# A decoder layer on eight cores: the gated recurrence takes its chunks in pairs

## The diff under test

For chunks 0 to 5 of each half and pass, the square of the decay, its logarithm, the exponential that makes the root, and the product with the gated input are each one operation over two neighbouring chunks (768 columns in place of twice 384). The gates, the decays and the scans stay single, and so do chunks 6 and 7. The temporaries lie in other places, so that the two chunks of a pair are neighbours; gelu has three buffers instead of two; the silu that writes over some of them waits for other steps. All orders of turns and banks are new.

```diff
@@ BANK_TURNS and TURNS: every string is a new one; one line of each is shown
-    "012345454545402154014032531025410203452132041245130521302415325402121421323520215032041254021502154310512013524053245132405132054132504135"
...
+    "012345034531425301425315310452310520431504123504120123413135241501023023510210403524013520153023052040432503542043214352143512541034210535"
...
+JOINT = 6
@@ -306,11 +305,12 @@
         def flat(ap):
             return ap.rearrange("p c n -> p (c n)")
 
-        def mix_temps(rows, spare):
+        def mix_temps(rows, spare, third):
             m = Half()
-            m.tg, m.xc = rows[:, 0, :], rows[:, 6, :]
-            m.gl = [rows[:, 7, :], rows[:, 5, :]]
-            m.hs, m.u, m.a, m.s = [[spare[:, i, :], rows[:, 1 + i, :]] for i in range(4)]
+            m.tg, m.xc = rows[:, 0, :], rows[:, 7, :]
+            m.s2, m.a2, m.hs2, m.u2 = spare[:, 0:2, :], spare[:, 2:4, :], rows[:, 1:3, :], rows[:, 3:5, :]
+            m.hs, m.u, m.a, m.s = [[two[:, i, :] for i in range(2)] for two in (m.hs2, m.u2, m.a2, m.s2)]
+            m.gl = [rows[:, 5, :], rows[:, 6, :], third]
             return m
 
         def mkhalf(sid):
@@ -334,10 +334,10 @@
             big32 = flat(g.big[:])[:, 16 * W:22 * W].bitcast(F32).rearrange("p (c n) -> p c n", c=3)
             g.c = [g.yg[:, 4 + d, :] for d in range(4)] + [big32[:, d, :] for d in range(3)] + [g.TX[:, 0, :]]
             spare = flat(g.big[:])[:, 8 * W:16 * W].bitcast(F32).rearrange("p (c n) -> p c n", c=4)
-            g.mix = [mix_temps(g.TX, spare) for si in range(PASSES)]
+            g.mix = [mix_temps(g.TX, spare, g.Cp[1]) for si in range(PASSES)]
             if sid == "b":
                 narrow = flat(g.TX[:]).rearrange("p (c n) -> p c n", c=12)
-                g.mix[S_OUT] = mix_temps(narrow, narrow[:, 8:12, :])
+                g.mix[S_OUT] = mix_temps(narrow, narrow[:, 8:12, :], g.Cp[1])
             g.PT = [g.TX[:, 1 + i, :].bitcast(BF16).rearrange("p (m n) -> p m n", m=2) for i in range(2)]
             g.rinv = [g.TX[:, 3 + i, :] for i in range(2)]
             g.cq = [g.sd[:].bitcast(BF16).rearrange("p (i n) -> p i n", i=2), g.Cp[0][:].bitcast(BF16).rearrange("p (i n) -> p i n", i=2)]
@@ -916,9 +916,9 @@
                 yield
                 tables(GELU)
                 act.wait_ge(*pe_mix("z4", si, sid, c))
-                if c >= 2:
-                    act.wait_ge(*dve_mix("ylru", si, sid, c - 2))
-                act.activation(out=g.mix[si].gl[c % 2][:, :n], in_=ps[bank_of["z4", si, sid, c]][:, :n], func=AF.Gelu_apprx_tanh).then_inc(
+                if c >= 3:
+                    act.wait_ge(*dve_mix("ylru", si, sid, c - 3))
+                act.activation(out=g.mix[si].gl[c % 3][:, :n], in_=ps[bank_of["z4", si, sid, c]][:, :n], func=AF.Gelu_apprx_tanh).then_inc(
                     *act_mix.up("gelu", si, sid, c))
 
             def mix_back(si, g, c):
@@ -936,7 +936,7 @@
                 act.activation(out=g.mix[si].xc[:, :n], in_=ps[bank_of["cv4", si, sid, c]][:, :n], func=AF.Identity, bias=V("lru_conv_b", c),
                                scale=1.0).then_inc(*act_mix.up("xc", si, sid, c))
 
-            def mix_tail(si, g, c):
+            def gate_r(si, g, c):
                 sid = g.sid
                 n = n_in(sid, si, "mx")
                 yield
@@ -948,24 +948,51 @@
                     act.wait_ge(*dve_const("hb"))
                 act.activation(out=g.mix[si].hs[c % 2][:, :n], in_=ps[bank_of["lr", si, sid, c]][:, :n], func=AF.Tanh, bias=hb[:, 0, c:c + 1], scale=0.5).then_inc(
                     *act_mix.up("tr", si, sid, c))
+
+            def gate_i(si, g, c):
+                sid = g.sid
+                n = n_in(sid, si, "mx")
                 yield
                 tables(GELU, SILU)
                 act.wait_ge(*pe_mix("li", si, sid, c))
                 act.activation(out=g.mix[si].u[c % 2][:, :n], in_=ps[bank_of["li", si, sid, c]][:, :n], func=AF.Tanh, bias=hb[:, 1, c:c + 1], scale=0.5).then_inc(
                     *act_mix.up("ti", si, sid, c))
+
+            def decay(si, g, c):
+                sid = g.sid
+                n = n_in(sid, si, "mx")
                 yield
                 tables(LOGEXP)
                 act.wait_ge(*act_mix("tr", si, sid, c))
                 act.activation(out=g.mix[si].a[c % 2][:, :n], in_=g.mix[si].hs[c % 2][:, :n], func=AF.Exp, bias=cAh[:, c:c + 1], scale=cAh[:, c:c + 1]).then_inc(
                     *act_mix.up("a", si, sid, c))
+
+            def root(si, g, c, s):
+                sid = g.sid
                 yield
                 tables(LOGEXP)
                 act.wait_ge(*dve_mix("aa", si, sid, c))
-                act.activation(out=g.mix[si].s[c % 2][:, :n], in_=g.mix[si].s[c % 2][:, :n], func=AF.Ln, bias=oneb[:, :], scale=-1.0).then_inc(*act_mix.up("l1", si, sid, c))
+                act.activation(out=s, in_=s, func=AF.Ln, bias=oneb[:, :], scale=-1.0).then_inc(*act_mix.up("l1", si, sid, c))
                 yield
                 tables(LOGEXP)
                 act.wait_ge(*act_mix("l1", si, sid, c))
-                act.activation(out=g.mix[si].s[c % 2][:, :n], in_=g.mix[si].s[c % 2][:, :n], func=AF.Exp, scale=0.5).then_inc(*act_mix.up("s", si, sid, c))
+                act.activation(out=s, in_=s, func=AF.Exp, scale=0.5).then_inc(*act_mix.up("s", si, sid, c))
+
+            def mix_tail(si, g, c):
+                n = n_in(g.sid, si, "mx")
+                yield from gate_r(si, g, c)
+                yield from gate_i(si, g, c)
+                yield from decay(si, g, c)
+                yield from root(si, g, c, g.mix[si].s[c % 2][:, :n])
+
+            def mix_tail_pair(si, g, c):
+                n = n_in(g.sid, si, "mx")
+                for k in (c, c + 1):
+                    yield from gate_r(si, g, k)
+                    yield from gate_i(si, g, k)
+                yield from decay(si, g, c)
+                yield from decay(si, g, c + 1)
+                yield from root(si, g, c + 1, g.mix[si].s2[:, :, :n])
 
             def conv_square(si, g, c):
                 sid = g.sid
@@ -993,8 +1020,8 @@
                 for d in range(8):
                     yield
                     tables(SILU)
-                    if d == 0 and (si, sid) != (S_OUT, "b"):
-                        act.wait_ge(*dve_mix("ylru", si, sid, 6))
+                    if d % 2 == 0 and (si, sid) != (S_OUT, "b"):
+                        act.wait_ge(*dve_mix(("u2", "u2", "scan", "scan")[d // 2], si, sid, (6, 7, 6, 7)[d // 2]))
                     act.wait_ge(*pe_mix("back", si, sid, d))
                     act.activation(out=tokens_of(g.big[:, 8 + d, :n]), in_=in_tokens(ps[bank_of["conf", si, sid, d]][:, :n]), func=AF.Silu,
                                    bias=V("conf_ln_b", d), scale=V("conf_ln_g", d)).then_inc(*act_mix.up("conf", si, sid, d))
@@ -1080,7 +1107,10 @@
             def recurrence(g):
                 for si in range(PASSES):
                     for c in range(8):
-                        yield from mix_tail(si, g, c)
+                        if c >= JOINT:
+                            yield from mix_tail(si, g, c)
+                        elif c % 2 == 0:
+                            yield from mix_tail_pair(si, g, c)
 
             def norm_sums(g):
                 for si in range(PASSES):
@@ -1264,26 +1294,35 @@
                 dve.scalar_tensor_tensor(out=groups(g.c[c][:, :n]), in0=groups(ps[bank_of["cv", si, sid, c]][:, :n]), scalar=0.5,
                                          in1=P("conf_conv_b", c, n // 4), op0=ALU.mult, op1=ALU.add).then_inc(*dve_mix.up("cv", si, sid, c))
 
-            def mix_tail(si, g, c):
-                sid = g.sid
-                n, pr = n_in(sid, si, "mx"), PROMPT[sid][si]
+            def u_gated(si, g, c):
+                sid = g.sid
+                n = n_in(sid, si, "mx")
                 yield
                 dve.wait_ge(*act_mix("ti", si, sid, c))
                 dve.wait_ge(*act_mix("xc", si, sid, c))
                 dve.scalar_tensor_tensor(out=g.mix[si].u[c % 2][:, :n], in0=g.mix[si].u[c % 2][:, :n], scalar=1.0, in1=g.mix[si].xc[:, :n], op0=ALU.add, op1=ALU.mult).then_inc(
                     *dve_mix.up("u1", si, sid, c))
+
+            def squared_decay(si, g, c, first, a, s):
+                sid = g.sid
                 yield
                 dve.wait_ge(*act_mix("a", si, sid, c))
-                if c >= 2:
+                if first >= 2:
                     dve.wait_ge(*dve_mix("u2", si, sid, c - 2))
-                dve.tensor_tensor(out=g.mix[si].s[c % 2][:, :n], in0=g.mix[si].a[c % 2][:, :n], in1=g.mix[si].a[c % 2][:, :n], op=ALU.mult).then_inc(*dve_mix.up("aa", si, sid, c))
+                dve.tensor_tensor(out=s, in0=a, in1=a, op=ALU.mult).then_inc(*dve_mix.up("aa", si, sid, c))
+
+            def u_scaled(si, g, c, u, s):
+                sid = g.sid
                 yield
                 dve.wait_ge(*act_mix("s", si, sid, c))
```

(81 more changed lines are left out.)

## What the kernel has to compute

```python
def rg_lru(x, h0, w_a, b_a, w_x, b_x, lam):
    ...
    log_a = -LRU_C * r * jax.nn.softplus(-lam.astype(jnp.float32))
    a = jnp.exp(log_a)
    u = jnp.sqrt(-jnp.expm1(2.0 * log_a)) * (i * x.astype(jnp.float32))
    ... # h[t] = a[t] * h[t - 1] + u[t]

def token_mixer(h, conv4_buf, lru_h0, conv31_buf, p):
    z = h @ p['w_in']
    z_x, z_g, z_v, z_gate = jnp.split(z, [D_LRU, 2 * D_LRU, 2 * D_LRU + D_CONV], axis=-1)
    xc, new_conv4 = causal_dwconv(z_x, conv4_buf, p['lru_conv_w'], p['lru_conv_b'])
    lru, new_h = rg_lru(xc, lru_h0, p['lru_w_a'], p['lru_b_a'], p['lru_w_x'], p['lru_b_x'], p['lru_lambda'])
    y_lru = jax.nn.gelu(z_g) * lru
    glu = z_v * jax.nn.sigmoid(z_gate)
    c, new_conv31 = causal_dwconv(glu, conv31_buf, p['conf_conv_w'], p['conf_conv_b'])
    y_conf = jax.nn.silu(layernorm(c, p['conf_ln_g'], p['conf_ln_b']))
    out = jnp.concatenate([y_lru, y_conf], axis=-1) @ p['w_out']
    return out, new_conv4, new_h, new_conv31
```

## The kernel as it stood

| what | value |
|---|---|
| time, median of 3 runs | 1815.81 us (1812.81 to 2043.86) |
| the profiled execution's own time | 1809.72 us |
| its span on the slowest core | 1808.2 us |
| TensorE (PE) matmul, busy | 1736.2 us (96%) |
| ScalarE (ACT), busy | 930.3 us (51%) |
| VectorE (DVE), busy | 896.3 us (50%) |
| ScalarE's table loads | 137, 175.8 us |
| mean granted TensorE clock of the core | 0.989 |

### Profiler output for the unedited kernel

How to read it: one execution, slowest core, us unless ns; L and a number is a source line. 1 busy time by engine, 2 the same in 40 slices (tenths; PEclk the granted TensorE clock), 3 DMA queues, 4 the chain that set the end, 5 groups by cost and what they waited for, 6 DMA issues and landing times.

```text
span 1808.2 us, 41699 instructions; the slowest of 8 cores (1801.5 to 1808.2 us)
## 1 busy us (share of the span) xinstructions
PE 1736.2 (96%) x14657; PEld 1131.7 (63%) x14657; DVE 896.3 (50%) x2156; ACT 930.3 (51%) x1821; POOL 224.0 (12%) x427
## 2 busy tenths in 40 slices
PE   6999999899899999999979999999999998999998
PEld 3665666555577776677746666666666665555666
DVE  2221678875532252167876622252127688754215
ACT  3312577776642342268987721251236788774123
POOL 2010111101111111012100001011010110000100
PEclk9999999999899999999999999999999999999999
DMA  9995889937999999689967748496655996552743
GB/s 189 180 154 94 146 130 169 153 52 120 194 170 172 168 195 163 103 135 159 170 113 129 129 72 129 73 194 98 102 98 84 163 156 111 94 80 39 126 85 100
DMA packets 71066, 234.60 MB, mean 130 GB/s; under 512 B 8528, under 2 KB 14800, under 8 KB 70096
## 3 DMA queue, kind: packets, MB, share of 16 engines
q0 software_dynamic: 60528, 210.59, 72.2%
q1 hardware_dynamic: 10336, 21.32, 4.0%
HBM read 428.16 MB, written 13.38 MB: 244 GB/s over the span
## 4 chain that ended last, share of the span: by engine, by line
PE 89%; DVE 4%; issue 3%; ACT 3%; DMA 1%; DVEq 0%; POOL 0%; ACTq 0%; POOLq 0%
PE ps L463 56%; PE ps L541 16%; PE ps L645 4%; PE ps L602 3%; PE ps L472 2%; PE ps L489 2%; PE ps L506 1%; PE ps L589 1%; DMA TX_b<-x_in 1%; PE ps L578 1%; PE ps L607 1%; PE ps L619 0%; ACT L199 0%; DVE yg_a L1143 0%; PE ps L686 0%
## 5 line engine op out<-in xcount | busy, mean ns | idle before, releaser
L463 PE MATMUL ps<-yg_a,ring 128*128 128x384 bf16 x2976 | 517.3, 327 | 1.3 <-DMA ring<-wgu 1.3
L463 PE MATMUL ps<-yg_b,ring 128*128 128x384 bf16 (+1 forms) x2976 | 462.3, 308 | 0.8 <-ACT Cp_b L899 0.5
L463 PEld LDWEIGHTS ps<-yg_a,ring 128*128 128x128 bf16 x2976 | 289.8, 98 | 190.3 <-issue 5.4
L463 PEld LDWEIGHTS ps<-yg_b,ring 128*128 128x128 bf16 x2976 | 289.3, 98 | 144.6 <-issue 2.0
L899 ACT ACTIVATE Cp_b<-ps 128x384 f32<-128x384 f32 (+1 forms) x132 | 59.0, 455 | 243.3 <-PE ps L463 207.8
L1179 DVE TENSOR_TENSOR big_b<-Cp_b,ps 128x384 bf16<-128x384 f32 (+1 forms) x132 | 66.0, 507 | 230.2 <-PE ps L463 169.7
L1179 DVE TENSOR_TENSOR big_a<-Cp_a,ps 128x384 bf16<-128x384 f32 x132 | 72.0, 552 | 216.6 <-PE ps L463 159.0
L541 PE MATMUL ps<-big_a,ring 128*128 128x384 bf16 x1056 | 177.9, 326 | 0.0
L199 ACT ACT_TABLE_LOAD x137 | 175.8, 1283 | 3.5 <-PEq L254 1.1
L899 ACT ACTIVATE Cp_a<-ps 128x384 f32<-128x384 f32 x132 | 63.8, 490 | 205.9 <-PE ps L463 178.5
L541 PEld LDWEIGHTS ps<-big_a,ring 128*128 128x128 bf16 x1056 | 103.1, 98 | 66.7
(11 more groups left out here) (323 smaller groups left out, 2421.5 us busy)
## 6 DMA issues: line engine op xcount, KB each, us to landing
ring<-wgu POOLq DMA_DIRECT2D x132, 512.0 KB, 10.5
ring<-wd POOLq DMA_DIRECT2D x66, 512.0 KB, 7.2
ring<-win POOLq DMA_DIRECT2D x48, 512.0 KB, 10.4
ring<-taps POOLq DMA_DIRECT2D x48, 512.0 KB, 13.5
ring<-wout POOLq DMA_DIRECT2D x24, 512.0 KB, 9.4
ring<-kTs POOLq DMA_DIRECT2D x16, 512.0 KB, 12.0
ring<-vs POOLq DMA_DIRECT2D x16, 512.0 KB, 10.8
ring<-taps POOLq DMA_DIRECT2D x24, 256.0 KB, 10.5
```

Of the source, the lines that this page charges most:

```text
L463: ins = pe.matmul(out, l, m, start=(k == 0), stop=(k == n - 1))
```

## Timing with the edit

Change in run time: +0.25%.

The changed kernel is slower than the one before by a quarter of a per cent: the ratio is 1.0025, with a 95% interval of 1.0016 to 1.0035, which is 4.5 us of 1814.86. Ratio and interval are of the runs in which neither die had a lowered clock (1815.91 to 1820.66 us after the change), and the median of all 20 runs, 1879.63 us, holds many others and says nothing of the change.

The account below looks back on a forecast made before the run. TensorE was taken to bound the kernel (matmuls 1736.2 of 1808.2 us). A credit of 10 us of its idle time less 4 us for waiting gave net 6 us, from 1815 to about 1809 us, range 1797 to 1822.

Parts of the forecast that it names:

- stay within 2%: Whole kernel: time within 2% of the kernel before, chance 0.95; faster by over 2% 0.02, slower by over 2% 0.03.
- What bounds the kernel: Whole kernel: TensorE bounds it, with a matmul under way for 1736.2 of 1808.2 us.
- The work saved: Late part of each mixer: some 45 us of ScalarE work and a few us of VectorE work go.
- 10 us for joining logarithms and roots: ScalarE, 18 pairs: sparing about 0.27 us of fixed time twice per pair gives about 10 us.
- 35 us for table loads: ScalarE, mixers of three passes: 10 tails instead of 16 need 9 fewer loads of 1283 ns, 35 us in all.
- What the saving is worth: TensorE, late in the three mixers: a third of its 29.1 us idle time is credited, 10 us.
- What the waiting costs: Weights can't come much faster, and first chunk's scan waits for second's root, delaying buffers for next gates: 4 us together.
- 4 us back: Taken off the 10 us credit for DMA-limited weights and the first chunk's scan held until the second chunk's root.

## Afterwards

### Why the prediction was right or wrong

The prediction was 6 us faster, from 1815 to about 1809; measured was 4.5 us slower (ratio 1.0025, 1.0016 to 1.0035). The direction was wrong. That the time would stay within 2% came true by luck: a cost of 38 us and a gain of 33, neither of them foreseen at its size, nearly cancel.

**What bounds the kernel: right.** TensorE is busy 1736.2 us before and 1737.5 after; the whole difference is its idle time, 72.0 and 80.2 us on the slowest cores.

**The work saved: wrong in its larger term.** The prediction had 10 us for joining logarithms and roots, and 35 us for table loads. The first was of the right kind and too large. Two logarithms of 384 columns take 2 x 611 ns and a joint one 935, two roots 2 x 517 and 839, so 0.48 us per pair and 8.7 us in 18. Operations in a row overlap, though: one of 0.60 us at 1500.28 us has the next behind it at 1500.79. With the joint operations split in two again in the changed kernel, ScalarE's busy time rose by 5.3 us, mean of eight cores. The Trainium skill, page "ScalarE: Activation LUTs", section "What ACT_TABLE_LOAD costs", has the same fixed part: about 280 ns for an operation whose bias is a pointer, 186 ns for one without; the trace agrees, with durations 287 and 195 ns shorter per joining. The 35 us for table loads did not come: they went from 137 to 136, 1.3 us. The prediction took 24 of the 28 loads of a mixer as belonging to the gates, decays and roots of its chunks, and cut them in proportion. But a load is paid where the merged order of two halves, their gelus and those steps changes from one set of functions to the other, and the new order changes as often: 23, 22 and 26 loads while TensorE does the chunks of the three passes, for 20, 24 and 25 before. Even with pairs on the orders of before they only fell to 131. ScalarE's busy time fell by 8.3 us, not by 45.

The Trainium skill, in the same section of the page "ScalarE: Activation LUTs", counts about 2.66 us for a switch, the load of 1283 ns and a drain of about 1380 ns. This trace agrees with the load and has no drain beside it: a function ends at 1502.23 us, the load starts at 1502.25, and the next function at 1503.54, 1.31 us in all.

**What the saving is worth: this step failed, and it turned the sign.** The prediction credited a third of the idle time that TensorE had late in the three mixers, 29.1 us, so 10 us. There it is 24.8 us after the change, 4.3 less, yet the kernel as a whole gained nothing. Splitting the joint operations again in the changed kernel, with its order kept, took the ratio from 1.0025 to 1.0029 (1.0017 to 1.0041): nothing measurable. The other part of the credit, the table loads, never came. ScalarE was not full on the whole (busy 310 of 388 us while TensorE did the mixers' chunks); TensorE waited there for the order of things, not for ScalarE's time.

**What the waiting costs: this step failed by the most.** The prediction took "4 us back", for weights that cannot come faster and for the first chunk's scan that waits for the second's root. The mechanism was named, and its size was off by far. With pairs on the orders of before the kernel was 1.021 of the one before (1.0196 to 1.0224), 38 us slower, 2.1 us for each of 18 pairs. With chunks 0 and 1 alone as a pair, 6 pairs in place of 18, cores at an unlowered clock took 12.3 us more than before, so pairs cost about alike. With only the first chunk's scan and its product with gelu moved behind the second chunk's product with the root, nothing joined and ScalarE's order untouched, it was 1.0115 (1.0095 to 1.0134), 21 us. The traces show why in the buffers: a chunk's gate is written where the scan of two chunks before lies. Before, it started 14 to 17 us after that scan had been used; in pairs, 2 to 4 us. With orders made for single chunks, a delay on VectorE then reaches ScalarE's gate, from there the PSUM bank that the gate is read from, and TensorE: one such gate waited 2.69 us for the product with gelu, and TensorE 3.57 us for the gate.

The net loss of 4.5 us is close to the "4 us back", and that is luck too: it is what is left of 38 us of waiting and of a change of orders that the sum did not hold.

**What the prediction left out: the new orders.** It gave them no term. They are worth more than all else in the change: they bring 1.021 down to 1.0025, some 33 us, while the slack between a scan's use and the next gate stays as short (1.7 to 4.0 us). So the main cause of the outcome is that pairing costs some 38 us of waiting on the old orders, new orders give back 33, and joint operations and table loads bring next to nothing; the new places of the temporaries cost nothing either (with them alone the kernel was 0.9998 of the one before, 0.9989 to 1.0008).

**Left open.** Of the last 4.5 us only a part is placed. While TensorE does the mixers' chunks it is idle 18.1 us in 392 in the changed kernel, and was 14.9 in 388 before, on the slowest cores. Over the whole kernel its waits rose by 5.2 us, mean of eight cores, of which 3.4 us are waits for weights (1.6 to 5.0 us). But single executions differ: the kernel with the new places alone, as fast as the one before, has 62.9 us of waits in place of 60.8, and 3.2 of them for weights. The new order with its joint operations split has 5.5 us of waits for weights; kernels with TensorE's old order have 1.5 to 3.2, however slow they are. That fits an order of TensorE that asks for weights at worse moments, but was not isolated: one engine's new order does not go with the other engines' old ones. Nor was the other half of pairing's 38 us (ScalarE's two decays and a joint root in a row) run alone, nor single chunks in a newly made order, so that nothing shows what new orders would bring without pairs. And the order used for the pairs was derived by rule from the old one, so 38 us is what pairing costs without a new order, not what it must cost.

### What to carry to other kernels

Before joining two steps, look up when the first one's result frees a buffer, and how much slack the next writer has: joining delays the first by a whole step and spends that slack, and where each engine works in a fixed order the delay is handed on even where no engine but TensorE is full. Count table loads in the merged order that will run, not per unit of work. When a change comes with a new order, run it on the old order too: here the two had opposite signs, -33 and +38 us, and neither shows in their sum of 4.5.

### What the runs showed of the hardware

A joint operation saves only the fixed part: in duration, on ScalarE 0.29 us for the logarithm with a pointer bias and 0.20 us for the exponential, on VectorE about 0.15 us (2 x 0.555 against 0.955 us for the square). Of busy time it saves less, since operations in a row overlap: 5.3 us in place of 8.7 on ScalarE over 18 pairs. A table load in a stream of work cost 1.31 us from the end of one function to the start of the next. Idle time on TensorE is not all that the waits went with: in the kernel with pairs on the old orders TensorE's busy time also rose, from 1736.2 to 1748.7 us with the same matmuls, where the granted clock was 0.97 and 0.96 in the first and third stretch of chunks in place of 0.99 and 1.00.
